# Differential attention of an eight-core decoder trunk: steps of one head, 256 queries and two key tiles, with the projections and output products between the steps

### What does this kernel compute?

```
q, k, v = jnp.split(h @ w_in, 3, axis=-1)            # 8 heads; q and k: two halves of 64, v: 128
q = rope_partial(q.reshape(B, T, 8, 2, 64), cos, sin) * 64 ** -0.5
k = rope_partial(k.reshape(B, T, 8, 2, 64), cos, sin)
s = einsum('bhiqd,bhikd->bhiqk', q, k)               # i: the two halves; causal mask
p = softmax(where(mask, s, -inf), axis=-1)
a = p[:, :, 0] - lam * p[:, :, 1]
o = rmsnorm(einsum('bhqk,bhkv->bhqv', a, v), subln_g) * (1.0 - lambda_init)
y = o.reshape(B, T, 1024) @ w_o                      # then x = x + gate_t * y
```

### Which lines change?

A step is now one head, 256 queries and two key tiles, for both halves at once: 36 steps per head, 288 in all. Scores use the key and query rows of one half (64 rows, no padding), the two halves going to two banks; ScalarE takes both halves and both key tiles of a step in one exponential of 1024 columns (two of them on the diagonal). The sums use a 64-column matrix of ones, one half writing rows 0 to 63 of a bank and the other rows 64 to 127, so that one reciprocal of 128x256 serves both halves; four DMAs per block spread it over all rows, and GpSimd multiplies. The projections of the next head, v of the next pair and the output products of finished blocks are set one piece per step behind the values, in banks 6 and 7; only the projections of head 0 and the v of pair 0 are made ahead of the steps. The angles are worked out in four parts, each behind one group of the first MLP, and the scalar lambda behind the first. One of the three weight slots serves as scratch during attention. The core of the diff (the removed functions are those shown above):

```diff
+SLOT = [i % 3 for i in range(24)] + [0, 1, 0, 1] + [(0, 2, 1)[(i - 28) % 3] for i in range(28, NBLK)]
...
-    return ("ao", b[1], 3, 7)
+    return ("ao", b[1], 1, 7)
...
+    return [(h, jq, kp) for h in range(8) for jq in (7, 0, 6, 1, 5, 2, 4, 3) for kp in range(jq + 1)]
...
+BLK_END = {(h, jq): s for s, (h, jq, kp) in enumerate(STEPS) if kp == jq}
+BLK_AT = {s: hq for hq, s in BLK_END.items()}
+BLK_NO = {BLK_AT[s]: n for n, s in enumerate(sorted(BLK_AT))}
+LAG_NRM, LAG_SQ, LAG_SS, LAG_RSTD, LAG_OUT = 4, 6, 8, 9, 13
...
+    fill = [[] for _ in range(NSTEP + 64)]
+    for hq, s in BLK_END.items():
+        fill[s + LAG_SS].append(("ss",) + hq + (7,))
+    ready = sorted((max(BLK_END[(2 * p + 1, 2 * j + e)] for e in range(2)) + LAG_OUT, p, j)
+                   for p in range(4) for j in range(4))
...
+    queue = [(at, p, j, dch) for at, p, j in ready for dch in range(8)]
+    for s in range(NSTEP):
+        h, t, c = s // 36, s % 4, (s % 36) // 4
+        proj = h < 7 and c < 8
+        if proj and t == 0:
+            fill[s].append(("pa", h + 1, c, 0, 6))
+        elif proj and t == 1:
+            fill[s].append(("pa", h + 1, c, 1, 6))
+        if h % 2 and h < 7 and c < 8 and t >= 2:
+            fill[s].append(("v", h // 2 + 1, 2 * c + t - 2, 7))
+        elif queue and queue[0][0] <= s:
+            fill[s].append(("o",) + queue.pop(0)[1:] + (7,))
+            if h == 7 and queue and queue[0][0] <= s:
+                fill[s].append(("o",) + queue.pop(0)[1:] + (6,))
+        if proj and t == 3:
+            fill[s].append(("pp", h + 1, c, 7))
+    rest = NSTEP
...
+            if g == 0:
+                claim(pe, T, free, 7, "lam", 5)
+                pe.wait_ge(*T.need("lam", 4))
+                pe.matmul(B.PS[7][:, 0:1], B.onesf[0:1, :], B.lsum[0:1, 4:5], start=True, stop=True).then_inc(
+                    *T.done("lamps"))
...
+def pe_scores(pe, T, B, s):
+    h, jq, kp = STEPS[s]
+    if s >= 2:
+        pe.wait_ge(*T.need("ape", s - 2))
+    if jq == 7 and kp == 0:
+        pe.wait_ge(*T.need("aqk", h, 7))
+    for e in range(2):
+        kt = 2 * kp + e
+        n0 = 128 if kp == jq and e else 0
+        for i in range(2):
+            rows = slice(64 * i, 64 * i + 64)
+            ins = pe.matmul(B.Sset[:, s % 2, i, e * 256 + n0:e * 256 + 256], B.k_[h % 2][rows, kt * 128:(kt + 1) * 128],
+                            B.q_[h % 2][rows, jq * 256 + n0:jq * 256 + 256], start=(e == 0), stop=(kp < jq),
+                            skip_group_check=True)
+    if kp == jq:
+        for i in range(2):
+            for e in range(2):
+                ins = pe.matmul(B.Sset[:, s % 2, i, e * 384:e * 384 + 128], B.identb, B.negmb, start=False, stop=True,
+                                skip_group_check=True)
+    ins.then_inc(*T.done("as", s))
+def pe_values(pe, T, B, s):
+    h, jq, kp = STEPS[s]
+    pe.wait_ge(*T.need("ape", s))
+    if kp == 0 and BLK_NO[(h, jq)] > 0:
+        n = BLK_NO[(h, jq)] - 1
+        pe.wait_ge(*T.need("acp", n))
+    for e in range(2):
+        kt = 2 * kp + e
+        n0 = 128 if kp == jq and e else 0
+        if jq == 7:
+            pe.wait_ge(*T.need("avc", h // 2, kt))
+        for i in range(2):
+            ins = pe.matmul(B.PS[4].rearrange("p (i c) -> p i c", i=2)[:, i, n0:256],
+                            B.v_[(h // 2) % 2][:, kt, (h % 2) * 128:(h % 2) * 128 + 128],
+                            B.pT[s % 3][:, i, e * 256 + n0:e * 256 + 256],
+                            start=(kp == 0 and e == 0 and i == 0), stop=(kp == jq and e == 1), skip_group_check=True)
+    ins.then_inc(*T.done("apv", s))
+def pe_sums(pe, T, B, s):
+    h, jq, kp = STEPS[s]
+    if kp == 0 and BLK_NO[(h, jq)] > 0:
+        pe.wait_ge(*T.need("arl", BLK_NO[(h, jq)] - 1))
+    for e in range(2):
+        n0 = 128 if kp == jq and e else 0
+        for i in range(2):
+            ins = pe.matmul(B.PS[5][64 * i:64 * i + 64, n0:256], B.onesb[:, 0:64],
+                            B.pT[s % 3][:, i, e * 256 + n0:e * 256 + 256],
+                            start=(kp == 0 and e == 0), stop=(kp == jq and e == 1), skip_group_check=True)
+    ins.then_inc(*T.done("asum", s))
...
+    pe_scores(pe, T, B, 0)
+    pe_scores(pe, T, B, 1)
+    for s in range(NALL):
+        if s + 2 < NSTEP:
+            pe_scores(pe, T, B, s + 2)
+        if 1 <= s <= NSTEP:
+            pe_sums(pe, T, B, s - 1)
+        if s < NSTEP:
+            pe_values(pe, T, B, s)
...
+            elif item[0] == "ss":
+                h, jq, b = item[1:]
+                n = BLK_NO[(h, jq)]
+                claim(pe, T, free, b, "aln", n)
+                pe.wait_ge(*T.need("asq", n))
+                pe.matmul(B.PS[b][:, 0:256], B.onesb[:], B.c_sq[n % 2], start=True, stop=True).then_inc(
+                    *T.done("ass", n))
+            elif item[0] == "o":
+                p, j, dch, b = item[1:]
+                wt = B.wsl[SLOT[BIDX[("att", p)]]]
+                claim(pe, T, free, b, "xa", p, j, dch)
+                for hh in range(2):
+                    pe.wait_ge(*T.need("aoT", max(BLK_NO[(2 * p + hh, 2 * j + e)] for e in range(2))))
+                    ins = pe.matmul(B.PS[b], wt[:, 6144 + hh * 1024 + dch * 128:6144 + hh * 1024 + (dch + 1) * 128],
+                                    B.oT[:, hh, ts_(j)], start=(hh == 0), stop=(hh == 1))
...
+            act_rope(act, T, B, g)
...
+            if kp < jq:
+                act.activation(B.pT[s % 3], B.Sset[:, s % 2], AF.Exp, scale=0.125).then_inc(*T.done("ape", s))
+            else:
+                act.activation(B.pT[s % 3][:, :, 0:256], B.Sset[:, s % 2, :, 0:256], AF.Exp, scale=0.125)
+                act.activation(B.pT[s % 3][:, :, 384:512], B.Sset[:, s % 2, :, 384:512], AF.Exp, scale=0.125).then_inc(
+                    *T.done("ape", s))
...
+    for s in range(1, NALL):
+        if s - 1 in BLK_AT:
+            n = BLK_NO[BLK_AT[s - 1]]
+            dve.wait_ge(*T.need("apv", s - 1))
+            if n >= 2:
+                dve.wait_ge(*T.need("ad", n - 2))
+            dve.tensor_copy(B.c_o[n % 2], B.PS[4]).then_inc(*T.done("acp", n))
+        if s - 2 in BLK_AT:
+            n = BLK_NO[BLK_AT[s - 2]]
+            dve.wait_ge(*T.need("asum", s - 2))
+            if n >= 2:
+                dve.wait_ge(B.rbsem[n % 2], 64 * (n // 2))
+            dve.reciprocal(B.c_rl[n % 2], B.PS[5][:, 0:256]).then_inc(*T.done("arl", n))
...
+        if s - 5 in BLK_AT:
+            n = BLK_NO[BLK_AT[s - 5]]
+            dve.wait_ge(*T.need("anrm", n))
+            if n >= 2:
+                dve.wait_ge(*T.need("aoT", n - 2))
+            o = B.c_o[n % 2].rearrange("p (i c) -> p i c", i=2)
+            dve.scalar_tensor_tensor(B.c_d[n % 2], o[:, 1], B.lamv[:, 0:1], o[:, 0], ALU.mult, ALU.add).then_inc(
+                *T.done("ad", n))
...
+        if s in (36 * 2 + 34, 36 * 4 + 34):
+            blk = a0 + 2 + (s // 36 - 2) // 2
+            pool_weights(pool, T, B, blk, blk + 1)
...
+        if s - LAG_NRM in BLK_AT:
+            n = BLK_NO[BLK_AT[s - LAG_NRM]]
+            pool.wait_ge(B.rbsem[n % 2], 64 * (n // 2 + 1))
+            pool.wait_ge(*T.need("acp", n))
...
+def sp_att(sp, T, B):
+    for n in range(64):
+        sp.wait_ge(*T.need("arl", n))
+        if n >= 2:
+            sp.wait_ge(*T.need("anrm", n - 2))
+        for i in range(2):
+            for half in range(2):
+                sp.dma_start(out=B.c_rb[n % 2][64 * half:64 * half + 64, i * 256:(i + 1) * 256],
+                             in_=B.c_rl[n % 2][64 * i:64 * i + 64, :]).then_inc(B.rbsem[n % 2], 16)
```

More of the change, by code:

```diff
@@ L120, in w_free, with att_steps @@
         return ("w2", b[1], b[2], 3, 7)
-    return ("ao", b[1], 3, 7)
+    return ("ao", b[1], 1, 7)
 def ts_(tb):
     return slice(tb * 512, (tb + 1) * 512)
[L128 to L144, removed]
+def att_steps():
+    return [(h, jq, kp) for h in range(8) for jq in (7, 0, 6, 1, 5, 2, 4, 3) for kp in range(jq + 1)]
@@ new lines, with att_fill @@
+STEPS = att_steps()
+NSTEP = len(STEPS)
+BLK_END = {(h, jq): s for s, (h, jq, kp) in enumerate(STEPS) if kp == jq}
+BLK_AT = {s: hq for hq, s in BLK_END.items()}
+BLK_NO = {BLK_AT[s]: n for n, s in enumerate(sorted(BLK_AT))}
+LAG_NRM, LAG_SQ, LAG_SS, LAG_RSTD, LAG_OUT = 4, 6, 8, 9, 13
+def att_fill():
+    fill = [[] for _ in range(NSTEP + 64)]
[20 more added lines that the diff above has]
+    rest = NSTEP
+    while queue:
+        while queue[0][0] > rest:
+            rest += 1
+        fill[rest].append(("o",) + queue.pop(0)[1:] + (7,))
+        if queue and queue[0][0] <= rest:
+            fill[rest].append(("o",) + queue.pop(0)[1:] + (6,))
+        rest += 1
+    while fill and not fill[-1]:
+        fill.pop()
+    return fill
@@ L148, in pe_ada, with fill_at, pa_bank, pp_bank @@
+FILL = att_fill()
+NALL = len(FILL) + 3
+def fill_at(s):
+    return FILL[s] if 0 <= s < len(FILL) else []
+def pa_bank(h, g):
+    return 6 if h else g % 2
+def pp_bank(h, g):
+    return 7 if h else 2 + g % 2
+def v_bank(p, tt):
```

(196 more changed lines are left out.)

267 lines of the change are left out of this document (87 added, 180 removed).

### Where does the old version spend its time?

The page is one execution under the profiler, slowest core; times in us unless marked ns, Lnnn a source line. Parts: engine busy times, 40 slices in busy tenths (PEclk is TensorE's granted clock), DMA queues, the critical chain, the costliest instruction groups (busy, mean ns, idle before and its releaser), DMA issues.

```text
span 2908.6 us, 33322 instructions; the slowest of 8 cores (2887.5 to 2908.6 us)
## 1 busy us (share of the span) xinstructions
PE 2174.6 (75%) x9898; PEld 961.5 (33%) x9898; DVE 1178.5 (41%) x1561; ACT 973.5 (33%) x1756; POOL 181.3 (6%) x168
## 2 busy tenths in 40 slices
PE   1547675774899999936686768768677838999995
PEld 0213322331344444412332423233242303444441
DVE  0033442324433343436453464455345434444444
ACT  0163433345502021161263146226324644012022
POOL 0000000000000000003100400310040000000000
PEclk7668887787899999957787888889788859999996
DMA  9820003003024332120000100100010010211102
GB/s 182 159 44 1 1 1 58 1 1 58 1 51 83 63 65 58 30 58 1 1 1 1 30 1 1 30 1 1 4 26 1 1 29 3 56 30 30 30 1 116
DMA packets 8155, 95.06 MB, mean 33 GB/s; under 512 B 898, under 2 KB 1155, under 8 KB 1331
## 3 DMA queue, kind: packets, MB, share of 16 engines
q0 software_dynamic: 5184, 75.50, 14.7%
q1 hardware_dynamic: 2804, 17.43, 1.7%
HBM read 160.03 MB, written 8.39 MB: 58 GB/s over the span
## 4 chain that ended last, share of the span: by engine, by line
PE 63%; DVE 12%; ACT 8%; issue 7%; another core or an unknown queue 3%; POOL 3%; DMA 2%; DVEq 1%; ACTq 0%; POOLq 0%; SPq 0%
PE ps L207 15%; PE ps L193 15%; PE ps L401 4%; PE ps L422 4%; PE ps L403 4%; PE ps L381 4%; DVE xTs L900 3%; PE ps L357 3%; PE ps L247 2%; PE ps L331 2%; PE ps L369 2%; PE ps L174 2%; DMA wsl<-wblk 2%; ACT U L471 2%
## 5 line engine op out<-in xcount | busy, mean ns | idle before, releaser
L193 PE MATMUL ps<-hTs,wsl 128*128 128x512 bf16 x2048 | 452.6, 384 | 13.7 <-DMA wsl<-wblk 9.2
L618 ACT ACTIVATE U<-ps 128x512 bf16<-128x512 f32 (+3 forms) x640 | 324.9, 532 | 358.1 <-PE ps L384 179.5
L207 PE MATMUL ps<-U,wsl 128*128 128x512 bf16 x2048 | 443.3, 379 | 0.0
L501 ACT ACTIVATE U<-ps 128x512 f32<-128x512 f32 x256 | 152.6, 597 | 470.7 <-PE ps L193 465.6
L712 DVE SCALAR_TENSOR_TENSOR xTs<-ps,modv,xTs 128x512 f32<-128x512 f32 x256 | 192.1, 751 | 244.8 <-PE ps L207 244.8
L704 DVE SCALAR_TENSOR_TENSOR U<-ps,U 128x512 bf16<-128x512 f32 x256 | 176.7, 691 | 280.6 <-ACT U L501 280.6
L193 PEld LDWEIGHTS ps<-hTs,wsl 128*128 128x128 bf16 x2048 | 202.0, 99 | 262.1 <-issue 27.2
L207 PEld LDWEIGHTS ps<-U,wsl 128*128 128x128 bf16 x2048 | 200.4, 98 | 241.6
L401 PE MATMUL ps<-U 128*128 128x512 bf16 (+3 forms) x640 | 236.3, 369 | 47.7 <-ACT U L618 23.1
L381 PE MATMUL ps<-U 128*128 128x512 bf16 (+3 forms) x640 | 233.9, 369 | 2.7 <-DVE U L859 2.7
L403 PE MATMUL ps<-U,onesb 128*128 128x512 bf16 (+3 forms) x640 | 235.1, 368 | 0.0
(11 more groups left out here) (129 smaller groups left out, 2173.7 us busy)
## 6 DMA issues: line engine op xcount, KB each, us to landing
wsl<-wblk POOLq DMA_DIRECT2D x36, 2048.0 KB, 17.0
xTs<-xT SPq DMA_DIRECT2D x8, 1024.0 KB, 77.2
outT<-xTs SPq DMA_DIRECT2D x8, 1024.0 KB, 10.4
cstf<-cst SPq DMA_DIRECT2D x1, 256.0 KB, 4.3
U<-wa SPq DMA_DIRECT2D x1, 192.0 KB, 92.4
U<-wa SPq DMA_DIRECT2D x1, 96.0 KB, 85.1
sms<-sm SPq DMA_DIRECT2D x1, 80.0 KB, 2.3
lrow<-rw SPq DMA_DIRECT2D x1, 1.0 KB
```

The costliest lines, as they stand in the source:

```text
L193: ins = pe.matmul(B.PS[b][:], w1[:, k * 1024 + j * 128:k * 1024 + (j + 1) * 128], B.hT[:, k, ts_(tb)], start=(k == 0), stop=(k == 7))
L207: ins = pe.matmul(B.PS[b][:], w2[:, j * 1024 + dch * 128:j * 1024 + (dch + 1) * 128], B.hid[:, j, ts_(tb)], start=(j == 0), stop=(j == 7))
L501: act.activation(B.msq[j % 2], B.PS[b][:], AF.Square).then_inc(*T.done("msq", l, g, tb, j))
L618: act.activation(B.pTb[step % 3][:, n0:512], B.PS[1 + step % 3][:, n0:512], AF.Exp, scale=0.125).then_inc(*T.done("ape", pr, step))
```

### How fast was the old version?

| | |
|---|---|
| time, median of 3 runs (lowest, highest) | 3008.65 us (2905.55, 3028.88) |
| the profiled execution: its time, span of its slowest core | 2909.65 us, 2908.6 us |
| spans of the eight cores in it | 2887.5 to 2908.6 us |
| granted TensorE clock, mean of that core, share of full speed | 0.841 |
| TensorE busy, 9898 matmuls | 2174.6 us (75%) |
| VectorE busy | 1178.5 us (41%) |
| ScalarE busy | 973.5 us (33%) |
| TensorE in the chain that ended last | 63% |

### What was predicted before the run?

TensorE bounds attention, through waits and a low clock rather than its rate. Steps of 677 us plus 35, 95, 16, 30 and 25 us give 878 for 1058, about 180 to 200 us less: 2715 us, range 2600 to 2840.

### Did it help?

Run time went down by 5.4%.

The changed kernel's undisturbed runs take 0.9457 of those of before (95% interval 0.9295 to 0.9619); its fastest runs are 2736.98 and 2738.52 us, and the median of all four is 2755.28 us. Some executions of either kernel were disturbed and longer by some per cent; the ratio compares the others. The profiled execution has a span of 2735.9 us, 173 us less than before.

A forecast was written before the change was run, and what follows sets the result against it.

The forecast's parts named there:

- The stage that the change reaches: Angle preparation to last output pieces: about 1050 us, TensorE-bound, some 610 us of columns, the rest waits and lower clock.
- A step: Attention: with the halves overlapping, values, scores and sums, a fill piece and shape changes take 2.15 us, 2.35 at nine-tenths clock.
- The exponential: ScalarE in each attention step: needs about 1.0 us, so it doesn't bound.
- The 288 steps: Attention's main loop: 677 us, before the added waits.
- a piece of projection or output work: Fill work in each attention step: about 0.9 us of TensorE time.
- Waits where two users of bank 7 share a step: Attention steps: the norm and the rotation share bank 7, adding about 95 us of waits.
- Late weights: Attention: 16 us added for weights that arrive late.
- the first head: Attention: 35 us added for the first head.
- the end: End of attention: 30 us added.
- The angles, moved behind the groups of the first MLP: Takes 35 us of angle work out of attention, giving perhaps 25 us back at the first MLP's group borders.
- its halving: Attention's reciprocals on VectorE: half the columns, counted as a saving; 3.36 us each before, two per block.
- The strongest case for a loss: Attention steps: no overlap, shape changes drain the array, banks and VectorE stop TensorE; 3.4 us a step, about 2990 us.

### Why was the prediction right?

The main cause of the measured gain is that TensorE waits less for VectorE to empty its banks, and that it then runs at a higher clock. In attention its idle time fell from 294 to 199 us, and its granted clock rose from 0.82 to 0.92 of full speed; the stage went from 1048 to 874 us, and no other stretch of the kernel changed by more than some 8 us. Two waits carry most of it. Spreading three quarters of the output pieces over the steps, alone in the kernel before, took away 71 us, and halving the reciprocals on top another 58 us, together 129 of 173 us: with nearly the same matmuls, 71 us of idle time and, the clock rising from 0.82 to 0.90, 59 us of busy time. The two are not independent: VectorE empties the bank of the output pieces too, and while it is busy with a long reciprocal the pieces wait. The other 44 us were not taken apart. With the output pieces put back into runs of eight the changed kernel took 2893.7 us (158 us more), with every reciprocal done twice 2889.8 us (154 us more).

That the matmuls of the two halves run beside each other is a cause too, but it mostly pays for the new form. With both halves on the same rows, so that they run one after the other, the kernel took 69 us more (2804.5 us). In that form TensorE was busy 782 us at a clock of 0.93, more than the 755 us at 0.82 of the kernel before; with the overlap it is 675 us at 0.92. Weighted by the clock (a rough estimate, since the clock is a mean over idle time too) that is 619 us before, 727 us without overlap, 621 us with it: by this estimate steps of 256 queries cost about what the overlap gives back.

Point by point:

- The stage that the change reaches was put at 1050 us, bound by TensorE, with about 610 us of columns and the rest waits and clock. It held 1048 us, and the experiments bear out that the rest is where the gain lay.
- A step was put at 2.15 us at full clock, with both halves overlapping, scores and sums at 0.5 us together, a guess of 0.25 us where the array's shape changes, and a clock of nine tenths. Steps without recorded waits are 2.03 to 2.10 us, scores and sums together 0.66 us with two of the three changes of shape in them, each of which costs about 0.1 us; the clock in the steps is 0.92. The exponential, put at about 1.0 us, took 1.02 us, and TensorE waited little for it (13 us for those of 1024 columns). So the overlap, the clock and even the guess held. The Trainium skill, in "TensorEngine Tiling (Array Packing)" under Theoretical Speedup, gives up to twofold for 64 rows or columns. Four score matmuls went from 0.53 to 0.32 us, a factor of 1.7 with the change of shape behind them, which agrees.
- The 288 steps came out near their sum partly by luck. The sum gave them 677 us of work and 111 us of waits (95 us for bank 7, 16 us for weights), 788 us; they took 807 us, but with 629 us busy and 178 us idle. The work was put too high because every step was charged 0.9 us for a piece of projection or output work: the pieces set into the steps hold some 487,000 columns, counted in the trace, or 1690 per step, about 0.7 us at 216 ns for 512 (an estimate). A slip of 11 us went the other way: 2.15 us at nine tenths of the clock is 2.39 us, and not the 2.35 us that were counted. The waits were put too low, above all by the reciprocal's. The two errors, 48 and 67 us, hide each other.
- Waits where two users of bank 7 share a step were put at 95 us. The waits of the rotation, v and the output pieces for banks 6 and 7 sum to 95 us.
- Late weights were put at 16 us and measured 21 us, the first head at 35 us and measured 41 us, the end at 30 us and measured 26 us.
- The angles, moved behind the groups of the first MLP, were to cost 25 us there. That MLP grew by 8 us only, from 493.9 to 502.0 us. This term was too large.
- What the sum left out is the wait for the reciprocal. The prediction counted its halving as pure gain, but one bank now takes all sums, and the first sums of a block wait until VectorE has read it: 45 us. The Trainium skill, in "TensorEngine Tiling (Array Packing)" under PSUM Bottleneck, says that tiling speeds up TensorE but not the emptying of its banks. This wait agrees: it is 32 us when the halves run one after the other and 45 us when they run side by side.
- The total, 2715 us, lies 21 us below the measured 2736 us, though the same parts measured 882 us where the sum gave 878 us. The sum was set against 1058 us instead of the 1050 us at which the stage had been put, and the forecast took off more than the 180 us that came out. 878 us for 1050 us would have been 172 us less, 2737 us.
- The strongest case for a loss, 3.4 us per step without overlap and with banks that stop most steps, didn't come: the 288 steps took 807 us, 2.8 us each with all waits.

The parts don't add up. Undone one at a time in the changed kernel, the overlap, the spread pieces, the spread projections (91 us more in one block per head) and the halved reciprocals cost 69, 158, 91 and 154 us, 472 us for a gain of 173 us. So the parts depend on one another in the new order of 64 short blocks with one bank for values and one for sums. What it would cost without any was not tried, nor was the move of the angles by itself.

### What carries over to other kernels?

A piece of work that goes through one bank repeats no faster than the way through the bank and back (1.66 us here); set it between steps that are longer than that, and the wait nearly vanishes (126 us became 17 us), between shorter ones (0.65 us) it is only partly filled. A long instruction of the engine that empties the bank adds to it: behind a reciprocal of 3.35 us such pieces waited up to 3.5 us. Price a wait of TensorE at more than its length, since the clock of the work behind it can fall: with the pieces put back into runs, 98 us more idle time brought 59 us more busy time with the very same matmuls. When buffers are merged (one bank for all sums), look up which slow reader now stands between two users; an engine that is busy 42% of the span can still set the pace.
